# An encoder layer whose expert loop works whole bodies of four groups: writing out the groups left over for each remainder

## The chip, the cores and the metric

One NeuronCore of a Trainium2 chip runs the whole program. The metric is the device time of one execution in microseconds, as the median of several runs. The engines are TensorE (PE in the profile; PEld is its weight load), VectorE (DVE), ScalarE (ACT), GpSimd (POOL) and SyncE (SP). Each reads its own stream of instructions; they meet at semaphores. A `q` behind an engine's name (PEldq, ACTq) marks work of the engine's sequencer: register operations, branches, loads of a value, the issue of a DMA.

## The reference, cut to what matters

One post-norm encoder layer on 512 tokens of width 1024: a token mixer (windowed attention beside a recurrent branch), cross-attention into 256 memory tokens, and a hierarchical mixture of experts. Only the last part is touched by the change:

```python
p_group = softmax(xt @ w_rg + b_rg);  p_g, g_idx = top_k(p_group, 1)     # 1 of 4 groups
top_v, top_i = top_k(softmax(logits of that group), 2)                   # 2 of its 4 experts
for e in range(16):
    h = silu(xt @ w_gate[e]) * (xt @ w_up[e])                            # 1024 -> 512
    y = y + gates[:, e:e + 1] * (h @ w_down[e])                          # 512 -> 1024
```

All matrices are float32. Each of the 16 experts has 6 MB of weights. 512 tokens times 2 choices are 1024 rows of expert work. How many rows each expert gets follows from the data; for the inputs of the reference the counts are 77, 101, 54, 82, 9, 17, 17, 13, 50, 64, 24, 64, 134, 62, 100 and 156.

## The kernel before

The experts' part comes last and takes the program's second half. The rows of one expert are worked on in groups of 32 (`GW`); an expert with 77 rows has three groups. With the counts above there are 39 groups. The kernel can't know this number when it is built, so each engine runs over groups like this: groups 0 to 3 (`BODY` = 4) stand written out; then a loop over `q` from 1 to 11 (`BODIES` = 12) holds a body of four groups, under the condition `q * BODY < n`, where `n` is the number of groups; behind the loop stands a short tail which finishes what is still in flight, the last two groups' second halves. So whole bodies are run: 40 groups here, the fortieth holding no token. After the last true body the loop makes its remaining passes with a false condition.

One group `c` is spread over the engines. TensorE (`pe_group`) transposes the gathered rows for every fourth group (`x_T`), multiplies by the gate and up weights in two parts (`gate_up`, line 2013, 64 matmuls together), transposes the hidden rows (`h_T`, line 2022, 4 matmuls) and multiplies by the down weights (`down`, line 2036, 32 matmuls). It works skewed: in the slot of group `c` stand `down(c - 2)`, `h_T(c - 1)` and `gate_up(c)`. ScalarE (`act_group`) applies silu, evacuates half of each result and issues the store of 32 rows to `moe_rows`. VectorE (`dve_group`) multiplies, evacuates the other half, and with ScalarE copies the weights of the next expert from where they landed (`land`, two places) into `scr`, from which TensorE reads (`copy`, lines 1600 and 1022; six pieces per expert). SyncE streams experts 3 to 15 into `land` as pieces come free (line 568). GpSimd gathers the rows of each body (line 664).

What depends on the data stands in a table `ctab` in SBUF which VectorE writes once, before the experts' work: the number of groups, the last group and the one before it, and a mark for each group that says which expert it is and whether it is that expert's first. An engine takes a value out of it with `table(...)` (line 449), a load of one value into a register. TensorE loads three before its group 1, ScalarE and VectorE five.

Behind the tail ScalarE waits until all stores have landed (line 1088), and GpSimd then gathers every token's two result rows (line 683). VectorE adds them to the residual, and the last layer norm ends the program.

An order written by hand sets the work of every engine. No planner is involved.

Of the kernel before, what the change touches and what calls it, by code (L numbers as in the profile page):

```python
# [12 lines left out]
ALU = mybir.AluOpType  # L13
ACT = mybir.ActivationFunctionType
AX = mybir.AxisListType.X

P = 128
# [21 lines left out]
NE = NG * EPG  # L39
# [12 lines left out]
GMAX = NE + (TOPK * T - 1) // GW  # L52
BODY = 4
BODIES = -(-GMAX // BODY)
CG = BODIES * BODY
# [8 lines left out]

T_N, T_DONE, T_LAST, T_PREV, T_STORED, T_MARK = 0, 1, 2, 3, 4, 5
T_ORDER = T_MARK + CG
TAB_W = T_ORDER + REST  # L70
FIRST = 32
# [110 lines left out]
def encoder_layer(nc, A, consts, rots, y_out):  # L182
# [22 lines left out]
    with ctx:  # L205
# [249 lines left out]
        def mark(eng, c):  # L455
            return table(eng, c + T_MARK, 0, FIRST + NE - 1)
# [236 lines left out]
        def _(eng):  # L693
# [331 lines left out]
            def silu(c, b):  # L1025
                eng.wait_ge(gateup_done, c + 1)
                eng.activation(silu_g[:, 0:CB], psum[0:64, 2 + b, 0:CB], ACT.Silu).then_inc(silu_done, 1)  # L1027

            def out_half(c, b, stored=None):

                eng.wait_ge(down_done, c + 1)
                if stored is not None:
                    eng.wait_ge(o_stored[b], stored)
                for j in range(CT // 2):
                    i = eng.activation(moe_o[b * GW:(b + 1) * GW, j * CB:(j + 1) * CB],  # L1035
                                       psum[j * GW:(j + 1) * GW, 4 + b, 0:CB], ACT.Copy)
                i.then_inc(o_act, 1)
                eng.wait_ge(o_act, c + 1)
                eng.wait_ge(o_dve, c + 1)
                rows = moe_rows[c * GW:(c + 1) * GW, :] if isinstance(c, int) else moe_rows[bass.ds(c * GW, GW), :]  # L1040
                eng.dma_start(rows, moe_o[b * GW:(b + 1) * GW, :]).then_inc(o_stored[b], 16)
# [2 lines left out]
                first_expert(i)  # L1044
            xgT_half(0)
            eng.wait_ge(table_done, 1)
            n = table(eng, T_N, NE, GMAX)
            done = table(eng, T_DONE, NE, CG)
            last = table(eng, T_LAST, NE - 1, CG - 1)
            before = table(eng, T_PREV, NE - 2, CG - 2)  # L1050
            stored = table(eng, T_STORED, NE * 8 - 16, CG * 8 - 16)
            def copies(m, parts, read):

                with eng.If(m >= FIRST):
# [3 lines left out]
            def evac_h(c):  # L1058

                eng.wait_ge(htrans_done, c + 1)  # L1060
                eng.activation(hT[:, 0:FFT * GW // 2], psum[:, 6, 0:FFT * GW // 2], ACT.Copy).then_inc(hT_act, 1)
# [15 lines left out]
            for g in range(1, BODY):  # L1077
                act_group(g, 0, g)
            with eng.Fori(1, BODIES) as q:
                with eng.If(q * BODY < n):  # L1080
                    for g in range(BODY):
                        act_group(q * BODY + g, q, g)
            silu(last, 1)
            out_half(before, 0, stored)
            evac_h(last)
            out_half(last, 1, stored)
            for b in range(2):
                eng.wait_ge(o_stored[b], done * 8)
            eng.activation(esk[:, 0, 0:1], esk[:, 0, 1:2], ACT.Copy).then_inc(all_stored, 1)

            def last_scale(t):
                eng.wait_ge(centred, t + 1)
# [11 lines left out]
        def _(eng):  # L1104
            steps = [0]

            def link(ins):

                steps[0] += 1
                ins.then_inc(dve_step, 1)  # L1110
                eng.wait_ge(dve_step, steps[0])
# [429 lines left out]
            for k in range(TOPK):  # L1541
# [2 lines left out]
            i.then_inc(selected, 1)  # L1544

            endb = kvm[:, 3, 0:CG * NE].rearrange("p (c e) -> p c e", e=NE)
            ctf, bodies, extra = rtmp(TAB_W), rtmp(BODIES), rtmp(1)
            ef = ctf[:, T_MARK:T_MARK + CG]
            holds = kvm[:, 3, 768:768 + REST * REST].rearrange("p (s e) -> p s e", s=REST)
            link(eng.tensor_tensor(holds, place[:, PRE:].unsqueeze(1).to_broadcast([P, REST, REST]),  # L1550
# [10 lines left out]
            free(i, g)  # L1561

            eng.tensor_scalar(ctf[:, T_N:T_N + 1], extra, float(NE), None, ALU.add)
            link(eng.tensor_scalar(ef, ef, float(NE - 1), None, ALU.min))
            link(eng.tensor_tensor(bodies, cst[:, C_BOD:C_BOD + BODIES],
                                   ctf[:, T_N:T_N + 1].to_broadcast([P, BODIES]), ALU.is_lt))
            link(eng.tensor_reduce(ctf[:, T_DONE:T_DONE + 1], bodies, AX, ALU.add))
            link(eng.tensor_scalar(ctf[:, T_DONE:T_DONE + 1], ctf[:, T_DONE:T_DONE + 1], float(BODY), None, ALU.mult))
            eng.tensor_scalar(ctf[:, T_LAST:T_LAST + 1], ctf[:, T_DONE:T_DONE + 1], -1.0, None, ALU.add)
            eng.tensor_scalar(ctf[:, T_PREV:T_PREV + 1], ctf[:, T_DONE:T_DONE + 1], -2.0, None, ALU.add)  # L1570
            eng.tensor_scalar(ctf[:, T_STORED:T_STORED + 1], ctf[:, T_DONE:T_DONE + 1], 8.0, -16.0, ALU.mult, ALU.add)
            newg = kvm[:, 3, 0:CG - 1]
            link(eng.tensor_tensor(newg, ef[:, 1:], ef[:, :CG - 1], ALU.is_gt))
            link(eng.scalar_tensor_tensor(ef[:, 1:], newg, float(FIRST), ef[:, 1:], ALU.mult, ALU.add))
# [50 lines left out]
            xgT_half(0)  # L1625
            for i in (4, 5):
                first_expert(i)
            n = table(eng, T_N, NE, GMAX)
            done = table(eng, T_DONE, NE, CG)
            last = table(eng, T_LAST, NE - 1, CG - 1)  # L1630
            before = table(eng, T_PREV, NE - 2, CG - 2)
            stored = table(eng, T_STORED, NE * 8 - 16, CG * 8 - 16)

            def copies(m, parts, read):

                with eng.If(m >= FIRST):
                    for i in parts:
                        copy(m & (FIRST - 1), i, read)
# [18 lines left out]
            for g in range(1, BODY):  # L1657
                m_last = dve_group(g, 0, g, m_last)
            with eng.Fori(1, BODIES) as q:
                with eng.If(q * BODY < n):  # L1660
                    m_last = mark(eng, q * BODY - 1)
                    for g in range(BODY):
                        m_last = dve_group(q * BODY + g, q, g, m_last)
            h_mul(last, 1)
            out_half(before, 0, stored)
            copies(mark(eng, last), (4, 5), (down_done, last))
            evac_h(last)
            out_half(last, 1, stored)

            eng.wait_ge(scaled, 3 * NT)  # L1670
            for t in range(NT):
# [12 lines left out]
        def _(eng):  # L1684
# [341 lines left out]
            def down(c, b, read):  # L2026
                eng.wait_ge(hT_act, c + 1)
                eng.wait_ge(hT_dve, c + 1)
                if read is not None:
                    eng.wait_ge(o_act, read)  # L2030
                    eng.wait_ge(o_dve, read)
                for f in range(FFT):
                    at = f % (CB // P) * 64 + f // (CB // P) * GW
                    for j in range(CT):
                        s = (f % 2) * D + j * CB
                        i = eng.matmul(psum[j * GW:(j + 1) * GW, 4 + b, 0:CB], hT[:, at:at + GW],  # L2036
                                       scr[:, 4 + f // 2, s:s + CB], start=f == 0, stop=f == FFT - 1)
                i.then_inc(down_done, 1)
# [7 lines left out]
            for i in (4, 5):  # L2046
                eng.wait_ge(w_copied[i], 1)
            eng.wait_ge(table_done, 1)
            n = table(eng, T_N, NE, GMAX)
            last = table(eng, T_LAST, NE - 1, CG - 1)  # L2050
            before = table(eng, T_PREV, NE - 2, CG - 2)

# [13 lines left out]
            for g in range(1, BODY):  # L2066
                pe_group(g, 0, g)
            with eng.Fori(1, BODIES) as q:
                with eng.If(q * BODY < n):
                    for g in range(BODY):  # L2070
                        pe_group(q * BODY + g, q, g)
            down(before, 0, before)
            h_T(last)
            down(last, 1, before)


_INS = ['x', 'mem', 'ln_in_g', 'ln_in_b', 'w_in', 'attn_sink', 'conv_w', 'conv_b', 'w_rgate', 'b_rgate',
# [24 lines left out]
```

## Time and profile before

| | us |
|---|---|
| median of 3 runs | 719.2 |
| lowest, highest | 718.0, 719.71 |
| the profiled execution, its own time | 721.15 |
| its span, first to last instruction | 719.3 |
| mean granted TensorE clock | 0.939 |
| TensorE busy | 606.9 |
| VectorE, ScalarE, GpSimd busy | 397.0, 301.0, 77.5 |

The table is of one profiled execution except for its first two lines. The span is 1.85 us shorter than the execution's own time: that much lies before the first and behind the last instruction. A busy TensorE is not TensorE at its peak: many of its matmuls here are 256 columns on 32 of the array's columns. A granted clock of 1.00 is 2.4 GHz, one of 0.50 is 1.2 GHz. A DMA share of about 1 means that the core's 16 DMA engines have no idle time.

### The profile page before, as it was taken

The page shows a single profiled execution, that of the slowest core. Times are in us where ns is not written, and L with a number is a line of the kernel's source. Part 1 is how long each engine was busy: PE and PEld are TensorE (multiplying, and loading weights), DVE is VectorE, ACT ScalarE, POOL GpSimd, SP SyncE. Part 2 cuts the span into 40 slices and gives each one's busy share as a digit, 9 for nine tenths or more (in the row PEclk, how much of TensorE's full clock was granted, in tenths as well). Part 3 has the DMA queues.
Part 4 walks back from the last instruction along what each step waited for, and adds up shares of the span by engine and source line. Part 5 has one row for each costly group of instructions (what it writes and reads, how often), then busy time and mean ns, then how long its engine had stood idle before and what let it go on. Part 6 is the DMA issues. An engine that isn't in the chain of part 4 may idle for free.

```text
span 719.3 us, 16035 instructions
## 1 busy us (share of the span) xinstructions
PE 606.9 (84%) x6044; PEld 443.2 (62%) x6044; DVE 397.0 (55%) x646; ACT 301.0 (42%) x562; POOL 77.5 (11%) x66
## 2 busy tenths in 40 slices
PE   3999999879789799989992499999999997888800
PEld 2998887678578788758782256656555654554500
DVE  2988222877856924350676534664636465444358
ACT  5963224397633435440121143534434445343232
POOL 1002500300000700000000700000000000000054
PEclk9999999989899999999997699999999998898955
DMA  9953732311242182372339357999999999998063
GB/s 296 359 118 133 269 125 73 50 59 60 94 140 60 31 291 95 99 270 92 117 133 406 135 171 282 389 398 398 398 383 375 398 398 396 398 396 302 22 225 132
DMA packets 89062, 161.25 MB, mean 224 GB/s; under 512 B 16704, under 2 KB 36288, under 8 KB 89024
## 3 DMA queue, kind: packets, MB, share of 16 engines
q1 hardware_dynamic: 82752, 139.78, 54.4%
q0 software_dynamic: 3776, 13.64, 5.5%
q10 hardware_dynamic: 2496, 7.34, 2.8%
q8 instruction: 22, 0.36, 0.2%
q14 instruction: 16, 0.13, 0.1%
HBM read 147.11 MB, written 13.63 MB: 223 GB/s over the span
## 4 chain that ended last, share of the span: by engine, by line
PE 58%; DVE 13%; DMA 11%; issue 7%; ACT 6%; SPq 3%; DVEq 1%; ACTq 1%; POOL 0%; POOLq 0%
PE psum L2013 13%; PE psum L1687 10%; PE psum L1689 10%; PE psum L1688 10%; DMA land<-in_w_up_e 6%; PE psum L2036 6%; SPq L568 2%; PE psum L2022 2%; PE psum L1912 2%; PE psum L1896 2%; DVE wring L1118 2%; PE psum L1697 2%; DMA x_rows<-xres 1%; DMA scr<-in_wk_mem 1%; PE psum L1999 1%
## 5 line engine op out<-in xcount | busy, mean ns | idle before, releaser
L2013 PE MATMUL psum<-scr,kvm 128*32 128x256 f32 x2560 | 153.4, 392 | 13.5 <-DVE kvm L1619 12.5
L2013 PEld LDWEIGHTS psum<-scr,kvm 128*32 128x32 f32 x2560 | 81.9, 112 | 67.6 <-issue 20.0
L1118 DVE TENSOR_TENSOR wring<-stage,wring 128x1024 fp32r<-128x1024 f32 x42 | 52.3, 1276 | 94.3 <-ACT wring L701 94.1
L1600 DVE COPY scr<-land 128x2048 f32 x60 | 72.0, 1219 | 32.6 <-DMA land<-in_w_up_e 16.7
L2036 PE MATMUL psum<-scr,qs 128*32 128x256 f32 x1280 | 78.8, 388 | 3.6 <-issue 1.5
L1687 PE MATMUL psum<-actT,wring 128*128 128x512 f32 (+1 forms) x192 | 72.0, 375 | 3.5 <-DVE actT L1169 3.5
L1688 PE MATMUL psum<-actT,wring 128*128 128x512 f32 (+1 forms) x192 | 71.4, 372 | 0.0
L1689 PE MATMUL psum<-actT,wring 128*128 128x512 f32 (+1 forms) x192 | 71.4, 372 | 0.0
L1022 ACT ACTIVATE scr<-land 128x2048 f32 x30 | 57.3, 1909 | 20.9 <-PE psum L2013 10.7
L2036 PEld LDWEIGHTS psum<-scr,qs 128*32 128x32 f32 x1280 | 42.5, 112 | 32.6 <-issue 9.1
L701 ACT ACTIVATE wring<-stage 128x1024 fp32r<-128x1024 f32 x42 | 42.8, 1061 | 46.8 <-PE psum L1689 31.8
L1605 DVE TENSOR_TENSOR kvm<-kvm,psum 64x256 f32<-64x256 f32 x40 | 16.9, 423 | 70.8 <-ACT kvm L1027 70.4
L1687 PE MATMUL psum<-wring,actT 128*128 128x512 f32 x128 | 51.6, 403 | 2.6 <-DVE actT L1396 1.7
L1619 DVE COPY kvm<-psum 32x256 f32<-32x256 f32 x80 | 33.8, 422 | 33.7 <-PE psum L2036 32.8
L1688 PE MATMUL psum<-wring,actT 128*128 128x512 f32 x128 | 50.7, 396 | 0.0
L1689 PE MATMUL psum<-wring,actT 128*128 128x512 f32 x128 | 50.7, 396 | 0.0
L1035 ACT ACTIVATE kvm<-psum 32x256 f32<-32x256 f32 x80 | 29.8, 373 | 41.0 <-PE psum L2036 40.3
L643 POOL TENSOR_SCALAR xres<-xres 128x1024 f32<-128x1024 f32 x12 | 35.0, 2944 | 102.7 <-PE psum L1697 102.6
L1687 PEld LDWEIGHTS psum<-actT,wring 128*128 128x128 f32 x192 | 36.2, 189 | 9.9 <-issue 3.9
L1689 PEld LDWEIGHTS psum<-actT,wring 128*128 128x128 f32 x192 | 36.2, 188 | 6.3
L1688 PEld LDWEIGHTS psum<-actT,wring 128*128 128x128 f32 x192 | 36.2, 189 | 6.1
L1027 ACT ACTIVATE kvm<-psum 64x256 f32<-64x256 f32 x40 | 14.8, 370 | 53.5 <-PE psum L2013 53.5
(265 smaller groups left out, 947.1 us busy)
## 6 DMA issues: line engine op xcount, KB each, us to landing
land<-in_w_gate_e SPq DMA_DIRECT2D x60, 512.0 KB, 11.0
land<-in_w_up_e SPq DMA_DIRECT2D x60, 512.0 KB, 11.8
land<-in_w_down_e SPq DMA_DIRECT2D x30, 1024.0 KB, 12.9
stage<-in_w_in SPq DMA_DIRECT2D x10, 512.0 KB, 5.2
moe_rows<-kvm ACTq DMA_DIRECT2D x40, 128.0 KB, 4.9
scr<-in_wk_mem SPq DMA_DIRECT2D x4, 1024.0 KB, 12.0
moe_rows<-qs POOLq DMA_DIRECT2D x8, 512.0 KB, 6.2
stage<-in_wv_mem SPq DMA_DIRECT2D x8, 512.0 KB, 4.2
```

The source lines that it names most:

```text
L643: eng.tensor_scalar(xres[:, t, :], xres[:, t, :], ALPHA, None, ALU.mult).then_inc(scaled, 1)
L701: eng.activation(wring[:, w % RING, 0, h * 1024:(h + 1) * 1024], landed(w, h), ACT.Copy).then_inc(w_hi, 1)
L1022: eng.activation(scr[:, i, :], land[:, bass.ds(((e + 1) & 1) * 6 + i, 1), :] .rearrange("p a n -> p (a n)"), ACT.Copy).then_inc(w_copied[i ...
L1035: i = eng.activation(moe_o[b * GW:(b + 1) * GW, j * CB:(j + 1) * CB], psum[j * GW:(j + 1) * GW, 4 + b, 0:CB], ACT.Copy)
L1118: eng.tensor_tensor(wring[:, w % RING, 1, s], landed(w, h), wring[:, w % RING, 0, s].bitcast(F32), ALU.subtract).then_inc(w_lo, 1)
L1600: eng.tensor_copy(scr[:, i, :], land[:, bass.ds(((e + 1) & 1) * 6 + i, 1), :] .rearrange("p a n -> p (a n)")).then_inc(w_copied[i], 1)
L1619: i = eng.tensor_copy(moe_o[b * GW:(b + 1) * GW, j * CB:(j + 1) * CB], psum[j * GW:(j + 1) * GW, 4 + b, 0:CB])
L1687: eng.matmul(out, s[0], m[0], start=first, stop=False)
L1688: eng.matmul(out, s[0], m[1], start=False, stop=False)
L1689: return eng.matmul(out, s[1], m[0], start=False, stop=last)
L2013: i = eng.matmul(psum[j * GW:(j + 1) * GW, 2 + g % 2, 0:CB], xgT[:, k, gx * GW:(gx + 1) * GW], scr[:, k // 2, s:s + CB], start=k == 0, sto ...
L2036: i = eng.matmul(psum[j * GW:(j + 1) * GW, 4 + b, 0:CB], hT[:, at:at + GW], scr[:, 4 + f // 2, s:s + CB], start=f == 0, stop=f == FFT - 1)
```

## The change

The table holds two other values. `T_MORE` is the number of true passes of the loop, now only as many as whole bodies fit in the number of groups, and `T_REST` is the remainder, 0 to 3. The loop's condition is `q <= more`. Behind the loop four blocks stand one after another, one for each remainder `r`, each under the condition `rest == r`. Block `r` holds `r` groups and then a copy of the tail, whose registers and waits are set for that remainder. With 39 groups `more` is 8 and `rest` is 3: groups 0 to 3, eight bodies, groups 36 to 38 in the fourth block. GpSimd's loop keeps its old condition.

```diff
-T_N, T_DONE, T_LAST, T_PREV, T_STORED, T_MARK = 0, 1, 2, 3, 4, 5
+T_N, T_MORE, T_REST, T_LAST, T_PREV, T_MARK = 0, 1, 2, 3, 4, 5
@@ ScalarE
-            n = table(eng, T_N, NE, GMAX)
-            done = table(eng, T_DONE, NE, CG)
+            more = table(eng, T_MORE, NE // BODY - 1, GMAX // BODY - 1)
+            rest = table(eng, T_REST, 0, BODY - 1)
             last = table(eng, T_LAST, NE - 1, CG - 1)
             before = table(eng, T_PREV, NE - 2, CG - 2)
-            stored = table(eng, T_STORED, NE * 8 - 16, CG * 8 - 16)
...
-                with eng.If(q * BODY < n):
+                with eng.If(q <= more):
                     for g in range(BODY):
                         act_group(q * BODY + g, q, g)
-            silu(last, 1)
-            out_half(before, 0, stored)
-            evac_h(last)
-            out_half(last, 1, stored)
-            for b in range(2):
-                eng.wait_ge(o_stored[b], done * 8)
-            eng.activation(esk[:, 0, 0:1], esk[:, 0, 1:2], ACT.Copy).then_inc(all_stored, 1)
+            for r in range(BODY):
+
+                with eng.If(rest == r):
+                    for g in range(r):
+                        act_group(more * BODY + (BODY + g), more + 1, g)
+                    silu(last, (r - 1) % 2)
+                    out_half(before, r % 2, more * 32 + (r + 2) // 2 * 16)
+                    evac_h(last)
+                    out_half(last, (r - 1) % 2, more * 32 + (r + 3) // 2 * 16)
+                    for b in range(2):
+                        eng.wait_ge(o_stored[b], more * 32 + (r + 5 - b) // 2 * 16)
+                    eng.activation(esk[:, 0, 0:1], esk[:, 0, 1:2], ACT.Copy).then_inc(all_stored, 1)
@@ VectorE, the table
             eng.tensor_scalar(ctf[:, T_N:T_N + 1], extra, float(NE), None, ALU.add)
+            eng.tensor_scalar(short, extra, float(NE - BODY), None, ALU.add)
             link(eng.tensor_scalar(ef, ef, float(NE - 1), None, ALU.min))
-            link(eng.tensor_tensor(bodies, cst[:, C_BOD:C_BOD + BODIES],
-                                   ctf[:, T_N:T_N + 1].to_broadcast([P, BODIES]), ALU.is_lt))
-            link(eng.tensor_reduce(ctf[:, T_DONE:T_DONE + 1], bodies, AX, ALU.add))
-            link(eng.tensor_scalar(ctf[:, T_DONE:T_DONE + 1], ctf[:, T_DONE:T_DONE + 1], float(BODY), None, ALU.mult))
...
+            link(eng.tensor_tensor(bodies, cst[:, C_BOD + 1:C_BOD + BODIES], short.to_broadcast([P, BODIES - 1]),
+                                   ALU.is_le))
+            link(eng.tensor_reduce(ctf[:, T_MORE:T_MORE + 1], bodies, AX, ALU.add))
+            eng.scalar_tensor_tensor(ctf[:, T_REST:T_REST + 1], ctf[:, T_MORE:T_MORE + 1], -float(BODY),
+                                     short, ALU.mult, ALU.add)
@@ TensorE
-            n = table(eng, T_N, NE, GMAX)
+            more = table(eng, T_MORE, NE // BODY - 1, GMAX // BODY - 1)
+            rest = table(eng, T_REST, 0, BODY - 1)
...
-                with eng.If(q * BODY < n):
+                with eng.If(q <= more):
                     for g in range(BODY):
                         pe_group(q * BODY + g, q, g)
-            down(before, 0, before)
-            h_T(last)
-            down(last, 1, before)
+            for r in range(BODY):
+                with eng.If(rest == r):
+                    for g in range(r):
+                        pe_group(more * BODY + (BODY + g), more + 1, g)
+                    down(before, r % 2, before)
+                    h_T(last)
+                    down(last, (r - 1) % 2, before)
```

VectorE's groups and tail are changed in the same way, with `h_mul(last, ...)` and the copy of the last down weights inside each block.

The first place is TensorE's program between the last group of the loop's body and the end, before the change. The names are SBUF and PSUM tensors; `qs` holds the transposed hidden rows, `scr` the weights; L2036 is `down`, L2022 is `h_T`.

```order
L2068 REGISTER_ALU
L2068 COMPARE_AND_BRANCH
L2027 REGISTER_ALU
L2036 MATMUL psum<-scr,qs 32x256 [waits o_act,o_dve,hT_dve,hT_act]
L2036 MATMUL psum<-scr,qs 32x256 x15
L2019 REGISTER_ALU
L2022 MATMUL psum<-cst,kvm 128x64 [waits h_ready]
L2022 MATMUL psum<-cst,kvm 128x64
```

The same place after the change, where the block for no remainder ends and the next one begins; L2044 is `down`, L2007 is `x_T`, L2082 the conditions of the blocks.

```order
L2044 MATMUL psum<-scr,qs 32x256 [waits o_act,o_dve,hT_dve,hT_act]
L2044 MATMUL psum<-scr,qs 32x256 x15
L2082 UNCONDITIONAL_BRANCH
L2082 COMPARE_AND_BRANCH
L2005 ISA
L2007 MATMUL psum<-cst,kvm 128x128 [waits gathered]
L2007 MATMUL psum<-cst,kvm 128x128 x7
```

The tail no longer follows the loop directly: a compare and branch stands before each block, and a core with remainder 3 branches over the blocks for 0, 1 and 2. These hold 68, 176 and 276 of TensorE's matmuls as the profile counts them (a group is 100, `x_T` 8, the tail 68).

The second place is TensorE's program between `gate_up` of group 0 and `h_T` of group 0, where it loads its values. Before the change:

```order
L449 TENSOR_LOAD ctab [waits table_done,w_copied5,w_copied4]
L449 ISA x2
L449 TENSOR_LOAD ctab
L449 ISA x2
L449 TENSOR_LOAD ctab
L449 ISA x2
L2022 MATMUL psum<-cst,kvm 128x64 [waits h_ready]
```

The same place after the change; the line numbers have shifted, L448 is the load and L2030 is `h_T`.

```order
L448 TENSOR_LOAD ctab [waits table_done,w_copied5,w_copied4]
L448 ISA x2
L448 TENSOR_LOAD ctab
L448 ISA x2
L448 TENSOR_LOAD ctab
L448 ISA x2
L448 TENSOR_LOAD ctab
L448 ISA x2
L2030 MATMUL psum<-cst,kvm 128x64 [waits h_ready]
```

TensorE has one load more than before; ScalarE and VectorE have four where they had five.

## Rows read from the trace of the kernel before

**Rows 1.** Stretches: window, us, PE PEld DVE ACT POOL busy (x), clock, DMA share, GB/s:

```profile
600.00:645.00 45.00, 35.59 (x517) 21.01 (x509) 22.23 (x33) 18.36 (x27) 1.14 (x2) 0.89 1.04 398
...
655.00:660.00 5.00, 1.86 (x32) 0.86 (x32) 1.95 (x3) 2.66 (x3) 0.00 (x0) 0.89 1.04 408
660.00:665.00 5.00, 4.73 (x48) 2.53 (x52) 0.77 (x3) 0.60 (x2) 0.00 (x0) 0.50 0.26 83
```

**Rows 2.** The chain that ended last, from 645 us (start, us, what):

```profile
645.99 11.71 DMA land<-in_w_up_e
...
660.27 3.64 PE psum L2013 x32
...
684.11 1.91 DMA moe_rows<-kvm
```

**Rows 3.** TensorE in order of time, 645 to 683 us (start, us, what):

```profile
645.55 1.09 PE L1999 MATMUL psum<-cst,kvm 128*128 128x128 f32 x8
...
649.02 3.66 PE L2013 MATMUL psum<-scr,kvm 128*32 128x256 f32 x64
...
660.27 3.64 PE L2013 MATMUL psum<-scr,kvm 128*32 128x256 f32 x32 [3.41 <-DVE kvm L1619]
663.65 2.94 PE L2036 MATMUL psum<-scr,qs 128*32 128x256 f32 x32
...
667.11 3.66 PE L2013 MATMUL psum<-scr,kvm 128*32 128x256 f32 x64
670.59 1.91 PE L2036 MATMUL psum<-scr,qs 128*32 128x256 f32 x32
...
673.01 3.66 PE L2013 MATMUL psum<-scr,kvm 128*32 128x256 f32 x64
677.29 1.93 PE L2036 MATMUL psum<-scr,qs 128*32 128x256 f32 x32 [0.62 <-issue]
...
681.01 1.93 PE L2036 MATMUL psum<-scr,qs 128*32 128x256 f32 x32 [1.21 <-ACT qs L1061]
```

**Rows 4.** Line 449, 409 to 414 us: count, ns min/median/max, first and last start:

```profile
L449 PEldq TENSOR_LOAD <-ctab x3: 305/308/496, 410.2 to 411.8; - x3
L449 PEldq SEQ_ASSERT  x3: 18/18/28, 411.0 to 412.4; - x3
```

**Rows 5.** All engines in order of time, 408 to 413 us:

```profile
412.04 0.42 DVE L1605 TENSOR_TENSOR kvm<-kvm,psum 64x256 f32<-64x256 f32 x1 [5.89 <-ACT kvm L1027]
412.52 0.52 PEld L2022 LDWEIGHTS psum<-cst,kvm 64*128 64x128 f32 x4 [1.43 <-DVE kvm L1605]
```

**Rows 6.** TensorE's loop, line 2068, whole span:

```profile
L2068 PEldq ALU_OP  x11: 32/32/36, 451.9 to 676.7; - x11
L2068 PEldq COMPARE_BRANCH  x11: 86/219/250, 452.0 to 676.8; - x11
```

**Rows 7.** Line 2068 again, 640 to 648 us, then 670 to 675.5 us:

```profile
L2068 PEldq ALU_OP  x1: 32/32/32, 644.1 to 644.1; - x1
...
L2068 PEldq ALU_OP  x1: 32/32/32, 675.2 to 675.2; - x1
```

**Rows 8.** ScalarE's loop, line 1079, whole span:

```profile
L1079 ACTq COMPARE_BRANCH  x11: 40/45/50, 451.8 to 675.3; - x11
```

**Rows 9.** The page: engines' busy time (us, share, instructions); queue: packets, MB, share:

```profile
PE 606.9 (84%) x6044; PEld 443.2 (62%) x6044; DVE 397.0 (55%) x646; ACT 301.0 (42%) x562; POOL 77.5 (11%) x66
...
q8 instruction: 22, 0.36, 0.2%
```

**Rows 10.** DMA queue q8, 0 to 400 us, then 400 to 460 us:

```profile
q8 instruction: 16, 0.26, 0.3%
...
q8 instruction: 6, 0.10, 0.6%
```

**Rows 11.** DMA in 452 to 456 us (no q8 in it), then 456 to 457 us:

```profile
DMA packets 709, 1.40 MB, mean 349 GB/s; under 512 B 49, under 2 KB 49, under 8 KB 709
...
q8 instruction: 1, 0.02, 6.0%
```

More of the change, by code:

```diff
@@ L1546, in _ @@
             endb = kvm[:, 3, 0:CG * NE].rearrange("p (c e) -> p c e", e=NE)
-            ctf, bodies, extra = rtmp(TAB_W), rtmp(BODIES), rtmp(1)
+            ctf, bodies, extra, short = rtmp(TAB_W), rtmp(BODIES - 1), rtmp(1), rtmp(1)
             ef = ctf[:, T_MARK:T_MARK + CG]
@@ L1563, in _ @@
             eng.tensor_scalar(ctf[:, T_N:T_N + 1], extra, float(NE), None, ALU.add)
+            eng.tensor_scalar(short, extra, float(NE - BODY), None, ALU.add)
             link(eng.tensor_scalar(ef, ef, float(NE - 1), None, ALU.min))
-            link(eng.tensor_tensor(bodies, cst[:, C_BOD:C_BOD + BODIES],
-                                   ctf[:, T_N:T_N + 1].to_broadcast([P, BODIES]), ALU.is_lt))
-            link(eng.tensor_reduce(ctf[:, T_DONE:T_DONE + 1], bodies, AX, ALU.add))
-            link(eng.tensor_scalar(ctf[:, T_DONE:T_DONE + 1], ctf[:, T_DONE:T_DONE + 1], float(BODY), None, ALU.mult))
-            eng.tensor_scalar(ctf[:, T_LAST:T_LAST + 1], ctf[:, T_DONE:T_DONE + 1], -1.0, None, ALU.add)
-            eng.tensor_scalar(ctf[:, T_PREV:T_PREV + 1], ctf[:, T_DONE:T_DONE + 1], -2.0, None, ALU.add)
-            eng.tensor_scalar(ctf[:, T_STORED:T_STORED + 1], ctf[:, T_DONE:T_DONE + 1], 8.0, -16.0, ALU.mult, ALU.add)
+            eng.tensor_scalar(ctf[:, T_LAST:T_LAST + 1], ctf[:, T_N:T_N + 1], -1.0, None, ALU.add)
+            eng.tensor_scalar(ctf[:, T_PREV:T_PREV + 1], ctf[:, T_N:T_N + 1], -2.0, None, ALU.add)
+            link(eng.tensor_tensor(bodies, cst[:, C_BOD + 1:C_BOD + BODIES], short.to_broadcast([P, BODIES - 1]),
[3 more added lines that the diff above has]
+                                     short, ALU.mult, ALU.add)
             newg = kvm[:, 3, 0:CG - 1]
@@ L1627, in _ @@
                 first_expert(i)
-            n = table(eng, T_N, NE, GMAX)
-            done = table(eng, T_DONE, NE, CG)
+            more = table(eng, T_MORE, NE // BODY - 1, GMAX // BODY - 1)
+            rest = table(eng, T_REST, 0, BODY - 1)
             last = table(eng, T_LAST, NE - 1, CG - 1)
             before = table(eng, T_PREV, NE - 2, CG - 2)
-            stored = table(eng, T_STORED, NE * 8 - 16, CG * 8 - 16)
             def copies(m, parts, read):
@@ L1663, in _ @@
                         m_last = dve_group(q * BODY + g, q, g, m_last)
[L1664 to L1668, printed above, removed]
+            for r in range(BODY):
+                with eng.If(rest == r):
+                    m_last = mark(eng, more * BODY + (BODY - 1))
+                    for g in range(r):
+                        m_last = dve_group(more * BODY + (BODY + g), more + 1, g, m_last)
+                    h_mul(last, (r - 1) % 2)
+                    out_half(before, r % 2, more * 32 + (r + 2) // 2 * 16)
+                    copies(m_last, (4, 5), (down_done, last))
+                    evac_h(last)
+                    out_half(last, (r - 1) % 2, more * 32 + (r + 3) // 2 * 16)
             eng.wait_ge(scaled, 3 * NT)
@@ L2048, in _ @@
             eng.wait_ge(table_done, 1)
-            n = table(eng, T_N, NE, GMAX)
+            more = table(eng, T_MORE, NE // BODY - 1, GMAX // BODY - 1)
+            rest = table(eng, T_REST, 0, BODY - 1)
             last = table(eng, T_LAST, NE - 1, CG - 1)
@@ L2068, in _ @@
             with eng.Fori(1, BODIES) as q:
-                with eng.If(q * BODY < n):
+                with eng.If(q <= more):
                     for g in range(BODY):
                         pe_group(q * BODY + g, q, g)
-            down(before, 0, before)
-            h_T(last)
-            down(last, 1, before)
+            for r in range(BODY):
+                with eng.If(rest == r):
+                    for g in range(r):
+                        pe_group(more * BODY + (BODY + g), more + 1, g)
+                    down(before, r % 2, before)
+                    h_T(last)
+                    down(last, (r - 1) % 2, before)
 _INS = ['x', 'mem', 'ln_in_g', 'ln_in_b', 'w_in', 'attn_sink', 'conv_w', 'conv_b', 'w_rgate', 'b_rgate',
```

## The prediction, made before the changed kernel was run

> **What bounds the kernel now.** I first read the stretches near the end of the experts' work. From 600 to 645 us the DMA engines are full (share 1.04, 398 GB/s) and so they are up to 660 us, while TensorE is busy for only 1.86 of the 5 us from 655 to 660; from 660 on the share falls to 0.26 and TensorE is busy throughout [rows 1]. So up to about 660 us the streaming of the experts' weights sets the time, and behind it TensorE's own chain. The chain of waits agrees: it passes through the landing of a piece of the last expert, which ends at 657.70, then through TensorE's matmuls, and leaves through the last store of 128 KB at 684.11 [rows 2].
>
> TensorE in order of time shows the groups [rows 3]. `x_T` at 645.55 opens body q = 9, `gate_up(36)` starts at 649.02, the second part of `gate_up(37)` at 660.27 after 3.41 us of idle time; then come `down(36)`, `gate_up(38)` at 667.11, `down(37)` at 670.59, `gate_up(39)` at 673.01, `down(38)` at 677.29 and `down(39)` at 681.01. By the reference's inputs there are 39 groups, so group 39 is empty and everything that belongs to it stands behind the last landing, on the path. The new `rest` is 3.
>
> **Term 1, the empty group: -6.7 us.** In the new block `down(37)` is followed by `h_T(38)` and `down(38)`, the last. Its place is 670.59 plus the distance of the last two `down`s in the old tail, 681.01 - 677.29 = 3.72, so 674.31 instead of 681.01 [rows 3]. That is -6.70 us: 5.9 us of group and 0.8 us that TensorE lost between loop and tail. What follows (evacuation, store, gathers, norm) keeps its length. VectorE's copy of the last down weights belongs to group 37's slot and stays.
>
> **Term 2, TensorE's fourth load: +0.6 us.** Its three loads start between 410.2 and 411.8, one every 0.8 us, and the last check of a value is at 412.4 [rows 4]. `h_T(0)` started at 412.52, and the operand it waited for was ready at 412.04 + 0.42 = 412.46 [rows 5]: the loads were just hidden. From load to check is 0.6 us, so with a fourth `h_T(0)` starts near 413.1, +0.6. From there the stage runs from TensorE to copies, to SyncE's loads, to landings, so I pass it on whole; the bounds are 0 and 0.8. ScalarE's and VectorE's saved loads and the one link fewer in VectorE's table gain nothing: both waited for TensorE here.
>
> **Term 3, branches: 0 us, but they use up cover.** TensorE's sequencer reached the end of body q = 8 at 644.1 and of the last body at 675.2; in the latter case two false passes later, at 676.7, it was at the loop's end again [rows 6, 7], so 0.75 us a pass. A branch taken costs it 0.22 us, one not taken 0.09 [rows 6] (ScalarE pays 0.045 [rows 8]). Now three false passes (2.25), the exit (0.1), three blocks branched over (0.3 each with the gap) and the entry (0.1) come: 644.1 + 3.4 = 647.5, `x_T` at 647.6 instead of 645.55, 2.0 late. The 3.41 us of idle time before 660.27 absorb that; 1.4 us of cover remain. If the cover were gone it would cost 2.0.
>
> **Term 4, fetching the code behind the loop: +6.6 us taken, between 0 and +11.** Queue q8 carries TensorE's instructions: 22 packets, 0.36 MB [rows 9], 16 of them up to 400 us and the other 6 up to 460 us [rows 10], none in the loop's later passes. TensorE ran 6044 matmuls with as many weight loads [rows 9]; a pass of the loop is 408 matmuls and ran 9 times, so the program holds 12088 - 8 x 816 = 5560 such instructions, 253 to a packet. Two things follow. Code that has run is kept: a pass of 816 instructions, 3.2 packets, repeats without a packet. And code is fetched barely ahead of need: at 451.9, when the first pass ended [rows 6], only 136 instructions of the program remained, and yet the last packet came at 456 to 457 and not in the four microseconds before [rows 11]. In the new program the block for r = 2 begins 68 + 176 = 244 matmuls, 488 instructions, behind the loop's end, or 1.9 packets, and with the compares in between just over two; the block for r = 3 begins 1040 instructions behind it, 4.1 packets. If one packet ahead is held, the branch to r = 2's compare and the branch to r = 3's each meet code that isn't there. The last packet shows a lag: 451.9 to somewhere in 456 to 457, 4.1 to 5.1 us with the DMA engines full; the other end is the packet's own time, 6.0% of 16 engines for 1 us, 0.96 us [rows 11]. I take 4.0 us each, near the row, since the trigger may lie a little behind 451.9. Two make 8.0: `x_T` at 655.6, 10.05 late; less 3.41 of cover, +6.6.
>
> TensorE's slow clock doesn't change this. It ran at 1.2 GHz (0.50) in 660 to 665 us after 3.4 us of idle time [rows 1, 3], which cost 3.64 - 1.93 and 2.94 - 1.91, 2.7 us in all. With idle time from 645.6 on it falls earlier and costs the same there.
>
> ScalarE and VectorE branch over far less code, and their work for group 35 is needed only after `x_T` and `down(34)`, 3 us into TensorE's late start, so I put them at 0 with one stall each; at two each they would still end with TensorE.
>
> What TensorE's trace suggests, the Trainium skill states as a rule (Runtime: NRT & Kernel Launch, section Instruction fetch mechanics): fetch runs sequentially ahead in blocks of 16 KiB or 256 instructions, and a branch taken to a block outside a window of two must first wait for a DMA. The rows agree on the block, 253 to a packet; a window of two is contradicted for TensorE, whose loop of 3.2 packets repeats without any. By that rule both branches stall as in my sum, by a window that reached five packets ahead neither would, and the sum would be without term 4.
>
> **Sum.** -6.70 + 0.6 + 0 + 6.6 = +0.5 us. Made against the profiled execution: span 719.3 to 719.8, its own time 721.15 to 721.7. The median of the runs shown is 719.2, 1.95 us below that execution; the same difference gives **719.7 us**. No change, then: the group that is saved is paid with waiting for code.
>
> **Rivals.**
> *A. No stall for code.* The sequencer has the code, by reading ahead during 190 us of loop passes. For it: in no row does a branch cost over 0.25 us [rows 6]; against it: rows 10 and 11, where even the program's last packet was not there early. Then -6.7 + 0.6 = -6.1, 713.1 us; if the shorter idle time before 660 also spares the slow clock, -8.8, 710.4 us.
> *B. One stall.* The compare before r = 2 lies within the packet held (1.9 packets against 2 is close), and only the branch to r = 3 misses. Or both miss at 2 us each. 2.0 + 4.0 - 3.4 = +2.6; -6.7 + 0.6 + 2.6 = -3.5, 715.7 us.
> *C.* My forecast, two stalls.
> *D. Slower: fetches in series.* Each miss also brings the next packet, and the branch to r = 3 queues behind it; or VectorE and ScalarE stall after TensorE instead of beside it. Place: TensorE's branches behind the loop. Price: a third 4.0, +4.5, 723.7 us. It decides as soon as the stalls add up to over 7.5 us: cover 3.4 less 2.0 of branches, plus the 6.1 that terms 1 and 2 leave. For it: C already stands at 8.0. Against it: no row shows one packet held up by another.
> *E. It does not do what it says.* The chip's routing differs from the reference's and gives 40 groups: remainder 0, the loop's nine bodies as before, and only term 2 is left: 719.8 us. Two experts with 64 rows are one row short of a third group, so it can't be ruled out; no other expert is near a multiple of 32 from below.
>
> **How the numbers follow.** A 0.15, B 0.27, C 0.33, D 0.20, E 0.05. C is the likeliest. A measurement of this kernel can tell about 0.2%, 1.4 us, from no change. Faster than 717.8: A, nearly all of B (0.25) and the low end of C with stalls of 3 us (0.05), 0.45. Within 0.2%: most of C (0.20), E and a rest of B, 0.27. Slower: D and the upper end of C with 5 us each (0.08), 0.28. The range for 8 in 10 runs from A without its clock gain to D, 713.0 to 723.8; C's own, with stalls of 3 to 5 us, is 717.7 to 721.7.
>
> **What would show it.** Right: 39 groups (39 VectorE multiplications `kvm<-kvm,psum`), the last two `down`s 3.7 us apart, TensorE's `h_T(0)` 0.6 us later against `gate_up(0)`; q8 packets near 647 to 657 us, a COMPARE_BRANCH or the gap behind it of several microseconds in the sequencer's rows, and `x_T` of group 36 about 10 us after the end of `gate_up(35)`. A is shown by `x_T` 2 us after it and a second part of `gate_up(37)` that still waits for the last landing. If term 1 is wrong, the distance from `gate_up(38)`'s end to the last store's issue is not the 7 us that it should be. The prediction fails if the code is there in time, or if one packet comes far faster than 4 us under load.

## The result: slower, by code that had to be fetched

The changed kernel takes 727.27 us (median of 4 runs, 725.51 to 728.28), the kernel before 718.77 us (718.0 to 719.71) beside it: a ratio of 1.0112, with a 95% interval from 1.0088 to 1.0136. That is 8.5 us more; beside later experiments the kernel before came out at 719.9 to 720.3 us, so the medians say 7 to 8.5 us. The two profiled executions differ by 6.1 us, 725.4 us of span against 719.3, and the comparison below is between these two.

The page of the changed kernel, its parts 1 and 3, answers to [rows 9] (engine: busy us, share, instructions; queue: packets, MB, share):

```profile
PE 601.0 (83%) x5944; PEld 438.5 (60%) x5944; DVE 395.4 (55%) x642; ACT 299.7 (41%) x558; POOL 76.3 (11%) x66
...
q8 instruction: 29, 0.48, 0.3%
```

TensorE ran exactly 100 matmuls fewer, one group, and its instruction queue q8 carried seven packets more, 29 where it had 22. The chain that ended last (start us, us, what) answers to [rows 2]:

```profile
644.34 3.64 PE psum L2021 x32
647.98 13.96 issue
661.94 1.96 PE psum L2007 x8
663.91 3.35 PE psum L2044 x32
...
690.08 1.96 DMA moe_rows<-kvm
```

The landing of the last weights at 657.70 [rows 2] has left the chain. In its place stands "issue", 13.96 us in which TensorE waited for nothing that the profile can name. TensorE in order of time answers to [rows 3]:

```profile
661.94 1.96 PE L2007 MATMUL psum<-cst,kvm 128*128 128x128 f32 x8 [13.96 <-issue]
...
679.63 3.66 PE L2021 MATMUL psum<-scr,kvm 128*32 128x256 f32 x64
683.11 1.91 PE L2044 MATMUL psum<-scr,qs 128*32 128x256 f32 x32
684.95 0.66 PE L2030 MATMUL psum<-cst,kvm 64*128 64x64 f32 x4
686.91 1.93 PE L2044 MATMUL psum<-scr,qs 128*32 128x256 f32 x32 [1.31 <-ACT qs L1059]
```

Here L2007 is `x_T(36)`, 16.4 us later than before. The tail is as it should be: the last two `down`s start 3.80 us apart. The line of the blocks' conditions, L2082, in two neighbouring stretches (name, count, ns min/median/max, first and last start) says what filled the 14 us:

```profile
L2082 PEldq COMPARE_BRANCH  x2: 207/3164/6122, 647.7 to 647.9; - x2
...
L2082 PEldq COMPARE_BRANCH  x2: 6122/6824/7526, 647.9 to 654.1; - x2
```

The first of three branches taken, over the block for remainder 0, took 0.21 us. The second, over the block for 1, took 6.12 us from 647.9 on. The third, over the block for 2, took 7.53 us from 654.1 on. In between, the DMA queues (647 to 660 us) show who was there:

```profile
DMA packets 2187, 5.06 MB, mean 389 GB/s; under 512 B 140, under 2 KB 140, under 8 KB 2181
...
q8 instruction: 3, 0.05, 2.2%
```

Three packets of TensorE's code among 2187, at 651.5, 657.3 and 657.6 us (the moment at which the profile books each). In the kernel before there were none after 460 us [rows 10].

### The profile page after: what moved, and what is told of

Its sections match the earlier page's. It is cut to its first block, busy times and chain, and to the rows that moved or that the text cites. A ratio compares the mean times of both kernels' runs of the same rounds, so it can differ in the third digit from the quotient of the medians.

```text
span 725.4 us, 15809 instructions
## 1 busy us (share of the span) xinstructions
PE 601.0 (83%) x5944; PEld 438.5 (60%) x5944; DVE 395.4 (55%) x642; ACT 299.7 (41%) x558; POOL 76.3 (11%) x66
## 4 chain that ended last, share of the span: by engine, by line
PE 58%; DVE 13%; issue 9%; DMA 6%; SPq 6%; ACT 5%; ACTq 1%; DVEq 1%; POOL 0%; POOLq 0%
PE psum L2021 12%; PE psum L1695 10%; PE psum L1697 10%; PE psum L1696 10%; PE psum L2044 6%; SPq L567 6%; DMA land<-in_w_up_e 2%; PE psum L2030 2%; PE psum L1920 2%; PE psum L1904 2%; DVE wring L1121 2%; PE psum L1705 2%; DMA x_rows<-xres 1%; PE psum L2007 1%; DMA scr<-in_wk_mem 1%
## 5 line engine op out<-in xcount | busy, mean ns | idle before, releaser
L2021 PE MATMUL psum<-scr,kvm 128*32 128x256 f32 x2496 | 149.5, 392 | 10.3 <-DVE kvm L1623 9.4
L2021 PEld LDWEIGHTS psum<-scr,kvm 128*32 128x32 f32 x2496 | 79.7, 112 | 63.5 <-issue 16.8
L2044 PE MATMUL psum<-scr,qs 128*32 128x256 f32 x1248 | 76.5, 386 | 3.1 <-ACT qs L1059 1.3
L2044 PEld LDWEIGHTS psum<-scr,qs 128*32 128x32 f32 x1248 | 40.7, 111 | 31.0 <-issue 7.4
```

The source lines that it names most:

```text
L2021: i = eng.matmul(psum[j * GW:(j + 1) * GW, 2 + g % 2, 0:CB], xgT[:, k, gx * GW:(gx + 1) * GW], scr[:, k // 2, s:s + CB], start=k == 0, sto ...
```

## The experiments

The theory after the result: TensorE's sequencer holds the code it has run and a little beyond; a branch further ahead waits until its target has been fetched; two such branches took 13.7 us. The rivals were that the conditions or the longer program cost something by themselves, that the stalls of ScalarE and VectorE count too, and that the empty group had never been on the path.

**The same blocks in another order.** All three engines:

```diff
-            for r in range(BODY):
+            for r in (3, 2, 1, 0):
```

> The changed kernel with the four blocks behind the loop in the order 3, 2, 1, 0 on all three engines; nothing else differs. Remainder 3 then follows the loop directly, and the other blocks are branched over behind it, where TensorE has nothing left to do. Theory (TensorE stood 13.7 us in two branches because the code they led to had to be fetched): no COMPARE_BRANCH of the blocks takes over 0.3 us, x_T of group 36 starts 2 us after gate_up(35) ends, and the time is that of before less terms 1 and 2, 718.8 - 6.1 = 712.7 us, 14 us under the changed kernel. Rival 1 (the stall comes from the branches' conditions or from the engine, not from where the code lies): as the changed kernel, 727 us. Rival 2 (the empty group was not on the path, and the stalls only add to it): about 719 us, the stalls gone and nothing gained.

Measured: 713.83 us (712.11 to 714.82), the kernel before 719.92 in the same comparison, ratio 0.9911 (0.9894 to 0.9927). The same instructions, with the same conditions, 13 us apart from the changed kernel by their order alone. TensorE in order of time:

```profile
647.37 1.09 PE L2007 MATMUL psum<-cst,kvm 128*128 128x128 f32 x8 [0.34 <-issue]
...
660.88 1.93 PE L2021 MATMUL psum<-scr,kvm 128*32 128x256 f32 x32 [2.21 <-DVE kvm L1623]
...
672.34 1.93 PE L2044 MATMUL psum<-scr,qs 128*32 128x256 f32 x32 [1.31 <-ACT qs L1059]
```

`x_T(36)` follows `gate_up(35)` after 0.34 us of idle time. The second part of `gate_up(37)` waits 2.21 us for the last landing and then runs at full clock, 1.93 us, where it took 3.64 us before [rows 3]. The last `down` starts 8.7 us earlier than before, 672.34 against 681.01. Rival 1 falls, and rival 2 with it.

Not all of the 8.7 us is the change's. In the profiled execution of the kernel before, TensorE ran slowly behind the last landing, which cost 2.7 us [rows 3]. Most of the other kernels that are the same up to this place did not. The one with four value loads (below), in which nothing else differs from before, ran slowly one group earlier and at full clock behind the landing:

```profile
644.74 3.64 PE L2013 MATMUL psum<-scr,kvm 128*32 128x256 f32 x32 [3.73 <-DVE kvm L1619]
...
661.33 1.93 PE L2013 MATMUL psum<-scr,kvm 128*32 128x256 f32 x32 [0.89 <-DVE kvm L1619]
...
679.38 1.93 PE L2036 MATMUL psum<-scr,qs 128*32 128x256 f32 x32 [1.21 <-ACT qs L1061]
```

The granted clock was 0.50 in the first of these and 1.00 in the second. The last `down` starts 7.0 us earlier with the new order than in this execution (672.34 against 679.38), near the 6.7 us of the group. Of the five kernels below that repeat the one before up to this place, four ran it at full clock in their profiled executions, so the place of the slow stretch differs from one execution to another. That the order also spares the slow clock is not shown.

Of the 8.7 us the span shows 6.8 (712.5 us). The rest is lost in the final gathers: the one on the chain landed 7.03 us after its issue, where it was 5.25 us before.

**The order changed on TensorE alone, and on the other two alone.**

> The order 3, 2, 1, 0 on TensorE alone; ScalarE and VectorE keep 0, 1, 2, 3. It asks whether TensorE's stalls are all of the loss. VectorE's product for group 35 came at 652.4 us in the changed kernel, about 5 us of it a stall of its own. Theory: h_T(35) waits for it until about 652.8 instead of 648.4, of which 3.4 us are covered by the wait for the last weights: about 1 us over the order 3, 2, 1, 0 everywhere, 713.7 us. Rival (the engines' stalls count alike, each on the path): 718 us or more.

Measured: 714.96 us, ratio 0.9932 (0.9909 to 0.9955), 1.1 us over the run above, though the two intervals overlap. Its trace shows the place, `h_T(35)` after `down(34)`:

```profile
653.84 0.66 PE L2030 MATMUL psum<-cst,kvm 64*128 64x64 f32 x4 [1.85 <-DVE kvm L1609]
```

> The order 3, 2, 1, 0 on ScalarE and VectorE alone; TensorE keeps 0, 1, 2, 3. Theory (TensorE's two stalls set the time, the others' lie beside them): as the changed kernel, 727 us, with two COMPARE_BRANCH of 6 to 8 us on TensorE. Rival (VectorE's stall of 5 us was part of the path): some 3 to 5 us less, 722 to 724 us.

Measured: 726.44 us, ratio 1.0094 (1.0068 to 1.0119). TensorE's longest compare and branch took 7.47 us there. So TensorE's stalls set the time. VectorE's lies beside them, and is worth 1 us, if anything, when TensorE's are gone.

**The far branch by itself.** The kernel before, with a block that is never run behind TensorE's loop, four lengths of it (`N` = 4, 7, 9 and 17: 256, 448, 576 and 1088 instructions):

```diff
+            with eng.If(last == before):
+                for _ in range(N):
+                    down(before, 0, before)
             down(before, 0, before)
             h_T(last)
             down(last, 1, before)
```

> The kernel before, with a block behind TensorE's loop whose condition is never true and which holds nine times down, 288 matmuls or 576 instructions, 2.3 packets. TensorE branches over it once, at about 677 us, where the DMA engines are nearly idle (share 0.10). Theory: the target isn't there, one stall, and with idle DMA engines it is short, 1 to 2 us; it lies open on the path, so +1 to +2 us against before. Rival 1 (a fetch on demand costs 6 to 7 us whatever the DMA engines do): +6 us. Rival 2 (branching over code costs nothing by itself): +0.3 us.

Measured: 725.1 us, ratio 1.0076 (1.0051 to 1.0101), 5.2 us more. By the time rival 1 looked right. The trace says otherwise:

```profile
L2072 PEldq COMPARE_BRANCH  x1: 3476/3476/3476, 674.5 to 674.5; - x1
...
678.38 3.29 PE L2036 MATMUL psum<-scr,qs 128*32 128x256 f32 x32 [4.17 <-issue]
```

The branch took 3.48 us, and the `down` behind it 3.29 us instead of 1.93: after 4.17 us of idle time its granted clock was 0.57 on average, most of it at 1.2 GHz, where `gate_up(39)` ahead of it had 1.00. Stall and slow clock together, 3.5 and 1.4 us, make most of the 5 us. My theory had the right mechanism and too small a number, 1 to 2 us.

> The kernel before with a block that is never run behind TensorE's loop, as in the run with nine times down, but with seven: 448 instructions instead of 576. In that run the branch took 3.48 us and the time rose by 5.2 us. Theory (the packet that follows the one being executed is held, further ones are fetched when branched to; the loop's end lies about 15 instructions into its packet of 256, so the next packet ends some 500 behind it): no stall, the branch takes 0.2 us, the same time as before within 0.5 us. Rival (any branch over more than a few instructions of code that hasn't run stalls, or the cost grows with the distance): 3 to 5 us more, as with 576.

Measured: 726.28 us against 720.02, ratio 1.0078 (1.0053 to 1.0103), no less than with 576. I was wrong about the time, and the trace shows why:

```profile
L2072 PEldq COMPARE_BRANCH  x1: 351/351/351, 677.3 to 677.3; - x1
...
680.66 3.64 PE L2036 MATMUL psum<-scr,qs 128*32 128x256 f32 x32 [3.72 <-issue]
```

The branch took only 0.35 us and the register operation at its target ran at 677.7, but the semaphore operations behind it stood still from 677.8 to 680.6. The code held ended a few instructions behind the target, some 450 to 480 behind the loop's end (my estimate: the 448 and the register and semaphore operations that lie with them). A packet of q8 came at 678.3.

> The kernel before with the block that is never run at four times down, 256 instructions. With seven times (448) the branch itself took 0.35 us and its target ran at once, but TensorE's sequencer stood still 2.8 us three instructions further on, so the code held ended there, some 463 instructions behind the loop's end. Theory: with 256 branched over, the target and the 143 instructions of the tail lie inside what is held: no stall anywhere, the time of before within 0.5 us. Rival (every branch into code that has not run stalls): 3 us and the slow clock, +5 us.

Measured: 720.94 us, ratio 1.0019 (0.9999 to 1.0039): 0.6 us over before, an interval that takes in no change at all, and the branch 0.35 us again.

```profile
L2072 PEldq COMPARE_BRANCH  x1: 351/351/351, 674.0 to 674.0; - x1
...
674.75 1.93 PE L2036 MATMUL psum<-scr,qs 128*32 128x256 f32 x32 [1.00 <-issue]
```

> The kernel before with the block that is never run at seventeen times down, 1088 instructions in one branch, 4.3 packets. With nine times (576) the branch took 3.48 us and the time rose by 5.2 us. Theory (one fetch for one target, whatever the distance): the branch takes 3.5 us, +5 us. Rival (the code in between is fetched in order too): four packets, 6 us or more in the branch, +8 us.

Measured: 725.57 us, ratio 1.0065 (1.0041 to 1.0089), 5.2 us over before, as with 576, and one packet, at 676.5, before the branch ended. Nearly twice the distance made the branch 0.3 us longer, so it waits for one fetch and not for the code in between:

```profile
L2072 PEldq COMPARE_BRANCH  x1: 3761/3761/3761, 675.6 to 675.6; - x1
```

**The same far branches with idle DMA engines.** The changed kernel, with the last two experts in the order of work (places 14 and 15) loaded only in part. It leaves out seven eighths of the columns of their weights, so that it is good for this question alone:

```diff
+                    m = n // 8 if place >= 14 else n
-                    eng.dma_start(dst.rearrange("p (k u n) -> p k u n", k=2, n=n)[:, :, u, :],
-                                  w[at:at + 256, :].rearrange("(k p) n -> p k n", p=P)).then_inc(moe_in[i], 16)
+                    eng.dma_start(dst.rearrange("p (k u n) -> p k u n", k=2, n=n)[:, :, u, 0:m],
+                                  w[at:at + 256, 0:m].rearrange("(k p) n -> p k n", p=P)).then_inc(moe_in[i], 16)
```

> The changed kernel with the last two experts' weights loaded only in part (an eighth of their columns; the other columns keep what lay there), so that the DMA engines are nearly idle when TensorE branches over the blocks. It asks what the full DMA engines add to a fetch on demand (6.1 and 7.5 us in the changed kernel). Theory: 3.5 us for the first branch, as behind the loop with idle engines, and 3.5 to 5 us for the second. Rival (the fetch takes the same whatever the DMA engines do, and 3.5 us was another kind of case): 6 to 7.5 us each. The time as such says little, since less is loaded.

Measured: the second and third branch took 3.76 and 4.93 us, against 6.12 and 7.53 us at the same places with full DMA engines (its time, 723.03 us in a single run, is of less loading):

```profile
DMA packets 5, 0.07 MB, mean 7 GB/s; under 512 B 0, under 2 KB 0, under 8 KB 0
...
L2083 PEldq COMPARE_BRANCH  x2: 3762/4344/4926, 647.9 to 651.8; - x2
```

So the weights' stream adds 2.4 and 2.6 us to a fetch. And the third branch is the longer one in both: by 1.4 and 1.2 us. There two packets came close together (657.3 and 657.6; here 652.3 and 652.7), which fits a fetch of the code behind the target of the second branch going ahead of the one for the third; that reading is argued, not shown. The extra time lies behind the packets, not before them: from the second packet to the end of the branch it was 4.0 us in both.

**The value loaded on TensorE.** Term 2 of the prediction alone:

```diff
+            spare = table(eng, T_DONE, NE, CG)
             last = table(eng, T_LAST, NE - 1, CG - 1)
             before = table(eng, T_PREV, NE - 2, CG - 2)
```

> The kernel before with one more value loaded on TensorE ahead of group 1 (it is not used): term 2 of the prediction alone. Theory: +0.6 us, h_T(0) 0.7 us behind the end of VectorE's product instead of 0.06. Rival: 0, since the stage waits for landed weights later on and takes the delay back.

Measured: 719.87 us against 720.02, ratio 0.999 (0.997 to 1.001). `h_T(0)` starts 0.36 us after its operand is ready (413.59 against 412.81 + 0.42), where it was 0.06 [rows 5]; so the delay at the place is about 0.3 us and nothing of it can be seen in the time. In the changed kernel `h_T(0)` starts 0.23 us after its operand (413.16 against 412.51 + 0.42). Whether the delay is taken back or lies within the uncertainty of 1.4 us stays open.

**Remainder 0 instead of 3.** The changed kernel and the nested order below, both told of one group more than there is; the fortieth group is empty, as in the kernel before, so all three do the same work:

```diff
-            eng.tensor_scalar(ctf[:, T_N:T_N + 1], extra, float(NE), None, ALU.add)
-            eng.tensor_scalar(short, extra, float(NE - BODY), None, ALU.add)
+            eng.tensor_scalar(ctf[:, T_N:T_N + 1], extra, float(NE + 1), None, ALU.add)
+            eng.tensor_scalar(short, extra, float(NE + 1 - BODY), None, ALU.add)
```

> The changed kernel, blocks in the order 0, 1, 2, 3, told that there is one group more than there is (40, the last one empty, as the kernel before works it): the remainder is 0 and its block follows the loop directly. It has all the code, conditions and value loads of the changed kernel and none of its far branches. Theory: the time of before, 719 to 720.5 us. Rival (the longer program or its conditions cost something by themselves): 722 us or more.

Measured: 721.07 us, ratio 1.0018 (1.0001 to 1.0035), 0.7 us over before. All the code is there, with its conditions and loads; what made the changed kernel slow is gone, as TensorE comes to the far branches only behind its last `down`.

> The nested order with block 3 first, told in the same way that there are 40 groups, so that the remainder is 0: TensorE now branches over the blocks for 3, 2 and 1, at about 676 us, with the DMA engines nearly idle and nothing to cover it. It asks what the order that is best for remainder 3 costs for another one. Theory: three fetches of 3.5 to 5 us, less 1.4 us that the sequencer is ahead, and the slow clock behind them: 11 to 14 us over before, 731 to 734 us. Rival (a branch far ahead costs as long as one fetch whatever stands between): 723 to 725 us.

Measured: 737.28 us, ratio 1.0227 (1.0192 to 1.0262), 17 us over before and 3 to 6 us above what I had expected; three branches of 3.75, 4.63 and 3.33 us, one after the other, in the block conditions:

```profile
L2082 PEldq COMPARE_BRANCH  x1: 3752/3752/3752, 679.2 to 679.2; - x1
...
L2082 PEldq COMPARE_BRANCH  x2: 3334/3981/4628, 683.2 to 687.9; - x2
...
691.76 1.08 PE L2044 MATMUL psum<-scr,qs 128*32 128x256 f32 x8 [12.83 <-issue]
```

11.7 us of stalls, a further 1.45 us of idle time within the first `down`, and the slow clock. Two packets fell into the branch of 4.63 us and one each into the other two, which is again the longer branch beside a pair of packets. The order that gains 6.7 us with this data (next experiment) loses 17 us where the remainder is 0.

**A version that beats both kernels.** The order 3, 2, 1, 0, and on TensorE one condition around the other blocks:

```diff
-            for r in (3, 2, 1, 0):
-                with eng.If(rest == r):
+            finish(3)
+            with eng.If(rest < 3):
+                for r in (2, 1, 0):
+                    finish(r)
```

`finish(r)` is the block for `r` under its condition `rest == r`, as before.

> The blocks in the order 3, 2, 1, 0 on all engines, and on TensorE the blocks for 2, 1 and 0 together under one more condition, so that after the block for 3 it branches once instead of three times. In the order 3, 2, 1, 0 the second of the final gathers landed 7.0 us after its issue instead of 5.3, beside packets of TensorE's leftover code. Theory: with one packet or two of them, and early, that gather takes 5.3 us again, 1.5 us less than the plain order: 712.3 us against before at 718.8. Rival (that landing is slow for another reason): as the plain order, 713.8 us.

Measured: 713.3 us (712.24 to 715.96), ratio 0.9892 (0.9865 to 0.9919), 6.7 us under before. In the profile the final gather on the chain took 5.23 us again:

```profile
676.36 1.94 DMA moe_rows<-kvm
...
680.57 5.23 DMA scr<-moe_rows,slot_i
```

Against the plain order the gain of 0.5 us is within the intervals, so the time doesn't settle what had slowed that gather, nor that nesting gains anything. In three runs the gather on the chain took 6.6 us or more: 7.03 and 6.64 us with the order 3, 2, 1, 0 on all engines and on TensorE alone, and 7.35 us with the changed kernel at remainder 0. In these three, TensorE was in its branches over leftover blocks at the time. In all others it wasn't, or had done, and the gather took 5.2 to 6.3 us. That is a coincidence seen three times, and not a cause shown.

## Why the prediction was wrong

It forecast 719.7 us and no change, with a range to 723.8; the kernel takes 727.27.

*Term 1, the empty group, -6.7 us: right.* The tail's spacing was forecast as 3.72 us and was 3.80 [rows 3]. Once the stalls were gone, the last `down` came 7.0 us earlier than in an execution with the same clock behind the landing. The order 3, 2, 1, 0 gained 6.1 us over before and the nested one 6.7. Terms 1 and 2 make 6.1 as well; that the medians agree so closely is in part luck, since the profile of that order lost 1.8 us in the final gather.

*Term 2, the fourth load, +0.6 us: too large.* 0.2 to 0.3 us at the place, none visible in the time.

*Term 3, the branches, hidden under the 3.41 us of cover: right.* In the changed kernel the three false passes took from 645.2 to 647.4 us, 0.75 us each, and with the order 3, 2, 1, 0 `x_T(36)` came in time for the last landing.

*Term 4, fetching the code: the mechanism was right and the size was the miss.* The two branches that stalled were the two that were named, and no other. This is the step that failed. Each was priced at 4.0 us, from the lag between the end of the loop's first pass, 451.9, and its packet at 456 to 457 us [rows 6, 11]. But a packet on its way is not yet code that runs: after the packet at 651.5 the sequencer needed until 654.0, after the one at 675.5 (576 instructions skipped, idle engines) until 678.0, 2.5 us in both. The row with the lag ends at the packet, and I read it as if the code could run from there. Measured were 6.12 and 7.53 us, 13.65 instead of 8.0, +5.65 us. With it the sum is 0.5 + 5.65 = +6.15 us, and the profiled executions differ by 6.1. That the two meet to 0.1 us is in part luck, as smaller misses cancel. Among them, TensorE came to the loop's end at 645.2 and not at 644.1, while the fourth load and the slow clock cost about 0.3 us less each than the sum has them. The step to the median missed as well. It carried over 1.95 us by which the profiled execution of before lay above its median, while that of the changed kernel lay on its own (727.24 and 727.27). The remaining 2.4 us of the 8.5 are this; later medians of before, up to 1.6 us higher, take back a good part of it.

*The clock.* "It costs the same there" held nearly: behind the stalls `x_T` and `down(34)` ran slowly, 1.96 and 3.42 us where they take 1.09 and 1.93, so 2.4 us against 2.7. But the stalls were not what first brought the clock down: the second part of `gate_up(35)`, ahead of them, already took 3.64 us, at a granted clock of 0.50 after 3.72 us of idle time. What the sum left out is that the slow stretch of the row it was read from is one execution's and not the kernel's.

*The rivals.* A is near what that order shows, 713.8 us against 713.1 forecast; its other figure, 710.4 us with the clock spared, was not reached. D had the right side, and its 723.7 us was still 3.6 us short. The point from which it decides, stalls over 7.5 us in all, agrees with the traces (13.65 - 7.5 = 6.15); of its mechanism, fetches in series, the longer third branch may be a part, which isn't shown. B and E didn't come: TensorE had two stalls, and VectorE multiplied 39 times.

*The rule of the Trainium skill* (Runtime: NRT & Kernel Launch, section Instruction fetch mechanics), that a branch taken out of the window waits for a fetch, holds here: 3.5 us with idle DMA engines, 6.1 with full ones. A window of two blocks is not what TensorE shows, which repeated a loop of 3.2 packets with none fetched. Ahead of what has run, though, it held little: targets 256 and 448 instructions behind the loop's end were there, one 576 behind it was not.

## What to carry to other kernels

Code that is written out for each case costs next to nothing while it is read in order (0.7 us here, with remainder 0), and a fetch on each branch past it into code that isn't held: here 3.3 to 7.5 us on TensorE, as much as a group of real work. So put the case that occurs next behind the loop, keep the code branched over within what is held (256 instructions here), or let stalls fall where an engine has nothing to do; and look for a slow COMPARE_BRANCH in the sequencer's rows wherever the chain says "issue". Before choosing an order for one remainder, price the others: the best one here costs 17 us with remainder 0.

## What the runs showed of the hardware that I had not expected

A fetch on demand has two parts, on either side of the packet of queue q8 that lies in it: 1.0 us from the branch to the packet with idle DMA engines (674.5 to 675.5), 3.6 us with full ones (647.9 to 651.5), and then 2.5 us until the next instruction in both; it was 2.8 and 2.9 us in two other stalls with idle engines (the first far branch with light loading, and 1088 instructions skipped). In the stalls with two packets it was longer.

A branch that is taken cost TensorE 0.21 us inside the loop and over the block for remainder 0, whose end had not run either and lies 136 matmuls and weight loads ahead. It cost 0.35 us for the targets 256 and 448 ahead, and 3.3 us or more where the target had to be fetched.

A stall has a second cost, about half as large again: behind 4.17 us of idle time TensorE ran at 1.2 GHz at first, so that a branch of 3.5 us cost 5 us in the time.
